# Weight units read ahead outside the ring in all three expert stages, with two loop turns written out in front of each loop

**Profiler page.** One profiled execution on the slowest core, in us unless ns is written; L12 is line 12 of the kernel. 1 busy time (PEld: TensorE's weight loads), 2 busy tenths in 40 slices (PEclk: granted clock), 3 DMA queues, 4 the chain that ended last, 5 costly groups with the idle time before them and its releaser, 6 DMA issues.

```text
span 1825.4 us, 25535 instructions
## 1 busy us (share of the span) xinstructions
PE 1648.3 (90%) x8424; PEld 914.6 (50%) x8425; DVE 802.8 (44%) x1440; ACT 392.9 (22%) x728; POOL 184.2 (10%) x508
## 2 busy tenths in 40 slices
PE   7999898899979979999999999999989988878885
PEld 6654554766644559656765495454443322222221
DVE  7842301787440055866676877556730000000002
ACT  2352311222231120142342110121141101011011
POOL 0210221000012220000000000000011110101010
PEclk9899999899989989999999999999999999999998
DMA  9106599675439972433513244423489999999995
GB/s 380 45 1 266 220 418 421 230 280 221 160 125 408 422 292 102 200 135 130 196 46 139 115 185 184 172 105 127 184 355 421 421 422 422 422 422 422 422 422 219
DMA packets 70761, 469.21 MB, mean 257 GB/s; under 512 B 7880, under 2 KB 12656, under 8 KB 15360
## 3 DMA queue, kind: packets, MB, share of 16 engines
q1 hardware_dynamic: 66304, 457.56, 61.3%
q10 hardware_dynamic: 4352, 10.35, 1.6%
HBM read 466.82 MB, written 1.06 MB: 256 GB/s over the span
## 4 chain that ended last, share of the span: by engine, by line
PE 63%; DMA 18%; DVE 13%; issue 3%; ACT 2%; SPq 0%; POOL 0%; DVEq 0%; ACTq 0%; PEld 0%; PEldq 0%; POOLq 0%
DMA ring_sb<-stream 18%; PE bank L412 15%; PE bank L3398 11%; PE bank L306 7%; PE bank L407 5%; PE bank L3433 4%; DVE ring_sb L506 3%; PE bank L3455 2%; PE bank L293 2%; PE bank L339 2%; PE bank L1278 1%; PE bank L2454 1%; PE bank L1268 1%; PE bank L840 1%; PE bank L1714 1%
## 5 line engine op out<-in xcount | busy, mean ns | idle before, releaser
L3398 PE MATMUL bank<-ring_sb,scratch_sb 128*64 128x256 f32 (+1 forms) x2048 | 346.6, 490 | 73.8 <-DMA ring_sb<-stream 60.7
L3398 PEld LDWEIGHTS bank<-ring_sb,scratch_sb 128*64 128x64 f32 x2048 | 149.5, 137 | 273.5 <-issue 180.9
L506 DVE TENSOR_TENSOR ring_sb<-ring_sb 128x2048 f32<-128x2048 f32 x76 | 176.8, 2326 | 96.7 <-PE bank L412 47.5
L3571 DVE TENSOR_TENSOR scratch_sb<-scratch_sb,bank 128x256 f32<-128x256 f32 (+1 forms) x32 | 17.8, 555 | 401.2 <-PE bank L3398 401.2
L3433 PE MATMUL bank<-ring_sb,scratch_sb 128*64 128x512 f32 x736 | 165.1, 597 | 0.0
L412 PE MATMUL bank<-ring_sb,scratch_sb 128*128 128x512 f32 x280 | 124.3, 601 | 9.0 <-DVEq L507 5.8
L3576 DVE COPY scratch_sb<-bank 128x512 f32<-128x512 f32 x32 | 22.1, 692 | 241.4 <-PE bank L3433 241.4
L412 PE MATMUL bank<-ring_sb 128*128 128x512 f32 x288 | 127.1, 593 | 1.3 <-DVEq L507 1.3
L306 PE MATMUL bank<-xT_sb,ring_sb 128*128 128x256 f32 x576 | 125.7, 380 | 0.0
L3696 ACT ACTIVATE scratch_sb<-bank 128x512 f32<-128x512 f32 (+2 forms) x96 | 43.7, 455 | 366.3 <-PE bank L3417 205.5
L306 PEld LDWEIGHTS bank<-xT_sb,ring_sb 128*128 128x128 f32 x576 | 109.2, 190 | 15.5 <-issue 0.9
(11 more groups left out here) (440 smaller groups left out, 1940.8 us busy)
## 6 DMA issues: line engine op xcount, KB each, us to landing
ring_sb<-stream SPq DMA_DIRECT2D x428, 1024.0 KB, 14.2
rows_sb<-rows ACTq DMA_DIRECT2D x12, 512.0 KB, 4.7
scratch_sb<-stream SPq DMA_DIRECT2D x3, 1024.0 KB, 11.2
xT_sb<-xT SPq DMA_DIRECT2D x2, 512.0 KB, 7.4
x_sb<-x SPq DMA_DIRECT2D x1, 1024.0 KB, 19.8
scratch_sb<-bias_by_distance ACTq DMA_DIRECT2D x1, 1024.0 KB, 5.2
xT_sb<-stream SPq DMA_DIRECT2D x1, 1024.0 KB, 15.2
out<-x_sb ACTq DMA_DIRECT2D x2, 512.0 KB, 2.6
```

Of the source, the lines that this page charges most:

```text
L506: steps(eng.tensor_tensor(net.slot(o), net.slot(a), net.slot(b), op))
L3398: mm = pe.matmul(T.bank[b][e * TILE:(e + 1) * TILE, 0:self.F], self.xs[e][:, kk, :], ws[e][:, k, cols], start=kk == 0, stop=kk == KT - 1, ...
```

**Timings so far.**

| | us |
|---|---|
| median of three runs | 1832.54 |
| the profiled execution | 1827.15 |
| its span, first to last instruction | 1825.4 |
| PE busy | 1648.3 (90%) |
| VectorE busy | 802.8 (44%) |
| ScalarE busy | 392.9 (22%) |
| GpSimd busy | 184.2 (10%) |
| bytes moved by DMA | 469.21 MB, mean 257 GB/s |

**Reference program.**

```python
def hier_moe_2(h, rg_w, rg_b, re_w, re_b, w_gate, w_up, w_down):
    ...
    group_logits = (x @ rg_w + rg_b).astype(jnp.float32)
    group_p = jax.nn.softmax(group_logits, axis=-1)
    g_sel = jnp.argmax(group_logits, axis=-1)
    ...
    top_v, top_i = lax.top_k(in_group, EXPERT_TOPK)
    top_w = jax.nn.softmax(top_v, axis=-1) * g_prob
    ...
    for gi in range(N_GROUPS):
        hg = jax.nn.silu(jnp.einsum('nd,edf->nef', x, wg[gi])) * jnp.einsum('nd,edf->nef', x, wu[gi])
        y = y + jnp.einsum('nef,efd->nd', hg * gates[:, gi, :, None], wd[gi])
    return y.reshape(bsz, seq, dm)
```

**Patch.**

`self.ahead` is filled for all three stages. That has these effects:

- PE: in stages 0 and 1 turns 0 and 1 are written out (each with both pairs and both overflow parts) and the loop runs turns 2 and 3. Turn 1 takes units 8 to 11 from the areas outside the ring.
- SP: in stages 0 and 1, four reads to the areas outside the ring come right behind turn 0's; then 20 reads in the order given above; then the loop with one pass (turn 3).
- The counts: a held slot gets one read fewer in the loop's count (`net.loads[...] -= 1`), and turn 1 waits for `ahead_loaded` at 64, 128 and 192 in stages 0, 1 and 2.

```diff
-        self.ahead = {}
-        if n == 2:
-            self.ahead = {8: (a.take(UNIT), "logits_kept", 1), 9: (a.take(UNIT), "logits_kept", 1),
-                          10: (net.xT.rearrange("p k t -> p (k t)"), "logits_kept", 1),
-                          11: (self.src.rearrange("p i d -> p (i d)"), "gathered", KT)}
+        self.ahead = {8: (a.take(UNIT), "logits_kept", 1), 9: (a.take(UNIT), "logits_kept", 1),
+                      10: (net.xT.rearrange("p k t -> p (k t)"), "logits_kept", 1),
+                      11: (self.src.rearrange("p i d -> p (i d)"), "gathered", KT)}
...
             net.place(first + j, self.turns)
+            if j in self.ahead:
+                net.loads[net.place_of[first + j][0]] -= 1
...
-                    pe.wait_ge(net.sem("ahead_loaded"), 16 * len(self.ahead))
+                    pe.wait_ge(net.sem("ahead_loaded"), 16 * len(self.ahead) * (self.n + 1))
```

**Effect.** New time over old: 1.007, so slower.

| | before | after |
|---|---|---|
| median | 1832.55 us (6 runs, 1829.05 to 1839.29) | 1843.8 us (6 runs, 1841.87 to 1853.73) |
| ratio | | 1.007, 95% interval 1.0044 to 1.0097 |
| profiled execution | 1827.15 us | 1842.26 us |
| its span | 1825.4 us | 1840.5 us |
| PE busy | 1648.3 us | 1657.6 us |

What follows compares the result with a forecast made beforehand. PE bounds stages 0 and 1, DMA stage 2. Reads -2.53 plus first runs +9.1 make +6.6 us, 1833.7 on the profiled execution; on the median the sum is 1839.1, forecast 1839, range 1829.5 to 1849 (8 in 10).

Steps and rivals of the forecast that it cites:

- Gain of stage 0: 2.53 us. Gain of stage 1: nothing.: Early reads remove stage 0's last-pair ring wait, 2.53 us; stage 1 gains nothing, as no wait there is for DMA.
- the sum's two terms for stage 0: Stage 0: early reads gain 2.53 us; its four new first runs cost their part of 9.1 us for both stages.
- Four units worth their full transfer time: Rival: PE behind the DMA throughout, so stages 0 and 1 each end 10.0 us sooner, 1812.5 us; chance 0.03.
- The new order of the reads: Turn 2's units 0 to 7 queue behind its units 8 to 11: no wait, some 13 us of slack.
- The `before` table: Rival: early reads delay this small read in stage 0, adding 5.1 us to the forecast, 1844 us; chance 0.03.
- I take half of the eight: 4 x 2.27 = 9.1 us: Stages 0 and 1: of eight new first runs of pair bodies, four wait for code, 2.27 us each.
- hardly any costs: Rival: written-out bodies reach the branch earlier, so code arrives in time; -2.53 to about +1, 1830 to 1834 us; chance 0.27.
- What the first pair of a stage loses is hidden behind the gather: Code waits in each stage's first pair cost nothing, being hidden behind the gather.
- all eight would pay: Rival: nearly every new first run in stages 0 and 1 costs 2.27 us, +15.6 in sum, 1848 us; chance 0.25.
- A stall in stage 2, whose bodies only shift against the block borders, stays under the DMA bound that follows. So these are 0.: Stage 2: any code stall is hidden by the DMA bound, 0 us.
- nearly twice as long: Stage 2's pairs, with 32 matmul records in place of 16, cover the sequencer's run through the branch; nothing lost.

Runs made afterwards that it cites:

- the even kernel before: Kernel before, without the change, with never executed instructions (109 and 63, 133 and 63, 186) placing its jumps evenly against the 16 KB blocks: 1835.03 us, ratio 0.9998.
- the evenly placed kernel: Changed kernel with 63 to 179 never executed instructions in overflow parts of stages 0, 1 and stage 2's first pair, placing all jumps evenly: 1828.57 us, ratio 0.9958.
- The two shifted kernels: Never executed instructions in stage 2's first pair: 128 in the changed kernel, 1835.9 us, ratio 1.0006; 168 in the kernel before, 1844.69 us, ratio 1.0061.
- the shifted one: Kernel before with 168 never executed instructions in stage 2's first pair, putting stage 2's code where the change had put it: 1844.69 us, ratio 1.0061.
- the one with code alone: Kernel before with the change's written-out turns on PE in stages 0 and 1 but without its early reads: 1852.35 us, ratio 1.008.
- the 8.1 us of plain matmuls: Kernel before with 9 more matmuls of zeros in turn 1 of stage 2, in front of its first matmuls: 1838.27 us, ratio 1.0038.
- the loop's delays: Kernel before with 4 more matmuls of zeros in each of turns 2 to 15 of stage 2: 1833.03 us, ratio 0.9994.
- the two delays: Kernel before with more matmuls of zeros in stage 2: 9 in turn 1, 1838.27 us; or 4 in each of turns 2 to 15, 1833.03 us.
- the kernel with the worst placement: Evenly placed changed kernel with 92 never executed instructions moved from ahead of stage 0 to ahead of stage 2: 1893.06 us, ratio 1.0339.

**Why the prediction was right, and where it was wrong.**

*What bounds the kernel, and the worth of the reads.* "Gain of stage 0: 2.53 us. Gain of stage 1: nothing." Both held as a reading of that trace: no ring wait is left in stage 0, its last distance fell from 16.2 to 13.3 us, and stage 1 shows no gain. What I did not see is that the 2.5 us were small only because a code stall stood in front of them: in stage 0 the two exchange (5.6 us of ring waits in the even kernel before). Four traces with the code of before in stage 0 show the exchange directly: where the first distance is 15.4, 15.4, 16.1 and 18.0 us, the last is 16.2, 16.2, 15.4 and 13.5, and the stage takes 97.7 to 98.0 in all four. So the sum's two terms for stage 0 were not independent. The reads gain 2.5 to 3.0 us beside the stall of before, 6.6 without stalls, and hardly anything beside the larger stalls of the written-out code, which leave no ring wait even without the reads. The slices were also read too quickly: ahead of stages 0 and 1 they show 266 and 220, and 160 and 125 GB/s, not almost nothing; the DMA stands nearly idle only in the last 20 us before each stage's pairs (46 GB/s from 182 to 200 us, 2 GB/s from 515 to 536).

*Four units worth their full transfer time* (1812.5 us) needed each stage to end 10 us sooner; stage 0 took 0.9 us less, stage 1 took 2.4 more. Even without code stalls the reads gave 6.6 us, in stage 0 alone.

*The new order of the reads.* "No wait": right, no ring wait appeared in turn 2 of either stage.

*The `before` table.* It landed 6.8 us after its issue at 177.28, and its matmul ran at 186.20, 0.3 us earlier than in the earlier trace rows. That rival did not happen.

*First runs of bodies, "I take half of the eight: 4 x 2.27 = 9.1 us".* The mechanism, PE waiting for code that it runs for the first time, was right, down to the 14 packets. The size was off by half. Stage 0's stalls cost 1.1 and 3.1 us in place of 2.1, stage 1's 1.3, 1.9 and 1.5 (and 0.1) in place of 2.5: together 4.5 us more and not 9.1. Five of ten first runs cost, which is my "half", but I counted the second pairs as unchanged, and they got cheaper, and the mean was 1.8. A coin for each was the wrong model: their places in the blocks decide, and these can be counted in the program as built. With that count the pairs that paid in stages 0 and 1 of the changed kernel are the five whose target lies 0.03 to 0.27 of a block ahead of a border not yet crossed (the next nearest, 0.34, didn't), and in these two stages the evenly placed kernel paid for none. The rival "hardly any costs" came true there, but by placing, not because the branch is reached earlier. "What the first pair of a stage loses is hidden behind the gather" is wrong as a rule: where stage 2's first branch took 3.35 us in place of 0.34, PE's idle time grew from 3.10 to 5.45 us.

The Trainium skill, Runtime: NRT & Kernel Launch, section on instruction fetch mechanics, says that a taken branch whose target isn't in the current window stalls the engine until it is fetched. Some rows of L3320 agree: 0.21 to 0.44 us where, by the count, the target is there, 5.99 and 6.02 us where it is not. But in stages 0 and 1 of the changed kernel all the branches are short (0.21 to 0.43 us), and the sequencer stops at a block border a few instructions behind the target, as at 1386.1 us in stage 2. The rule taken alone ("all eight would pay", my first rival) fails in the even kernel, where the skipped part, 1.1 block, ends in a block that, as I read it, was asked for in good time.

*The step that failed: "A stall in stage 2, whose bodies only shift against the block borders, stays under the DMA bound that follows. So these are 0."* Two things were wrong in it. The stalls themselves were not the 0 of the earlier trace rows; they were 4.7 and 6.3 us, because 13.8 blocks more of code in front moved both jumps from a third of the way into a block to its last twentieth (counted in the programs as built). The two shifted kernels show this in both directions. That these pairs are "nearly twice as long", the prediction's reason for their costing nothing, did not protect them. And the bound does not hide them. At the start of stage 2 the ring is full, so SP can only read as fast as PE frees slots; a PE that stands still stops the DMA, and in a stage bounded by the DMA nearly all of the stopped time comes out at the end. From first to last product the stage absorbs about 2 us and gives the rest: 11.0 us of stall give 8.7 in the changed kernel, 11.2 give 9.4 in the shifted one, 13.8 give 11.6 in the one with code alone, and the 8.1 us of plain matmuls give 6.0. Later in the stage, with empty slots in hand, a delay is hidden, as the loop's delays show.

*The sum.* Forecast -2.5 + 9.1 = +6.6 us. Of the 15.1 in the traces, stages 0 and 1 from product to product are +1.5, stage 2 is +8.7, and +4.9 lie ahead of and between the stages (-0.54 + 3.11 + 2.37). The forecast's 1839 was near because two misses, one each way, partly cancelled: the new first runs cost 4.6 us less than forecast, stage 2 lost 8.7 us where I had put 0. That it lay in the range is partly luck. Of the +4.9, the trace shows 2.7 as slow matmuls of stage 1's first pair (L3398 9.82 us in place of 7.13), in this window:

```profile
535.00:539.00 4.00, 3.62 (x18) 2.35 (x20) 0.00 (x0) 1.28 (x1) 2.97 (x10) 0.50 0.87 304
```

Why the clock was at 0.50 there, and at 1.00 in the kernel before after an equally long idle time (3.39 and 3.34 us), no run of mine settles. The time between stages 0 and 1 has an order, though. From the last product of stage 0 to the first of stage 1 it is 236.8 to 237.1 us in the four traces whose code is in its old place up to there (before, before shifted, and the two delays), and 239.9 to 246.7 us in the seven where it has moved. That goes with the place of the code; how it comes about is not shown. Between the last product of stage 1 and the first of stage 2 the traces scatter from 733 to 739 us; the five with the missed first branch have 736 to 739, the others 733 to 738.

**What to carry to other kernels.**

Code that is written out or moved on an engine near its limit costs at its jumps, and which jump pays is decided by where it and its target lie against the block borders: count that in the built program, also in stages that the change doesn't touch, before giving it a chance. Padding moves every later jump and lengthens the one that it stands in, so count again after padding. A stall at the start of a DMA-bound stage with a full buffer is not hidden; ask at each point how many free slots the DMA has in hand. And a wait that is small may only be small because another stands in front of it: take the first away and measure again before calling the second worthless.

**What the runs showed of the hardware.**

- A distance of 92 never executed instructions makes 1893.06 of 1828.57 us, 3.5%; no instruction that runs was changed.
- A missed jump took up to 6.4 us of PE's sequencer. The same jump at the same place took 3.12, 3.16, 4.10 and 5.34 us in four traces. In the kernel with the worst placement one q8 packet was fetched between 212 and 219 us; it began at 215.6, 3.5 us after the branch that needed it, and took 1.26 us, while the weight queue was busy 99.5% of that window.
- The loops of stages 0 and 1 in the evenly placed kernel before span five blocks and run eight pairs each; q8 fetched 55 packets in all, two more than the 53 of before for 2.2 blocks more of code. What was once loaded stayed, as far as these five blocks go.
- After most of the longer stalls (3.15 to 4.7 us of idle time in stage 2, in the worst kernel and in stage 1 of the shifted one) the granted clock was below 1 for several microseconds, which added 1.4 to 2.1 us to the matmuls. After one of 3.23 us, in stage 1 of the kernel with the delay in turn 1, it was not: the 64 matmuls took 7.13 us as always. Such stretches also stood in other places between the stages: with the kernel before at 455 to 462 us the clock was 1.00, with its evenly placed form 0.67, for the same instructions. That makes 2 to 6 us of difference between traces whose cause is open, and a reason to compare stage by stage.
